# Norm sums as two float32r matmuls, and their place in the FFNs moved behind the fifth unit

## The edit

For the four folded norms other than `mix` (norms 1, 3, 5 and 7) the total is first split: ScalarE copies it to a float32r high half, VectorE subtracts that from the total for the low half, and TensorE sums the two over partitions by two float32r matmuls in one bank, in place of one float32 matmul. The halves use the space of `sq`. `ones` becomes a float32r tile, filled by way of `ident`. In the FFNs the sum moves from ahead of the fifth unit (u = 4) to behind it. ScalarE's copy stands at the head of `act_inverse`, VectorE's subtraction at the end of the additions in `dve_norm`.

```diff
+                self.parts = self.fold and name != "mix"
...
+        def act_total(act, n):
+            act.wait_ge(n.added, n.adds)
+            act.activation(total_part(0), n.total, ACT.Copy).then_inc(n.total_hi, 1)
+
+        def dve_total(dve, n):
+            dve.wait_ge(n.total_hi, 1)
+            dve.tensor_tensor(total_part(1), n.total, total_part(0).bitcast(F32), ALU.subtract).then_inc(n.total_lo, 1)
+
         def pe_stat(pe, n):
+            if n.parts:
+                pe.wait_ge(n.total_lo, 1)
+                for part in range(2):
+                    mm = pe.matmul(PS[:, STAT, :], ones[:, :], total_part(part), start=(part == 0), stop=(part == 1))
+                mm.then_inc(norm_summed, 1)
+                return
             pe.wait_ge(n.added, n.adds)
...
         def act_inverse(act, n):
+            if n.parts:
+                act_total(act, n)
...
             for k in range(1, n.adds + 1):
                 dve_add(dve, n, k)
+            if n.parts:
+                dve_total(dve, n)
...
             pe_first(pe, norm, u_up, 4, late=1 if norm is n_ffn2 else 0)
-            pe_stat(pe, norm)
             for u in range(4, 2 * FC):
                 pe.wait_ge(lo_done, u_up + u + 1)
                 if u >= 6 and u % 2 == 0:
                     pe.wait_ge(zs, z0 + u - 4)
                 pe_chunk(pe, (u_up + u) % RING, pair_bank(u // 2) + u % 2)
+                if u == 4:
+                    pe_stat(pe, norm)
```

More of the change, by code:

```diff
@@ L224, in build @@
         par = sb("par", [P, N_PARAMS])
-        ones = sb("ones", [P, P])
+        ones = sb("ones", [P, P], F32R)
         ident = sb("ident", [P, P])
@@ L231, in build @@
         sb("gap1", [P, 8])
+        with ExitStack() as scope:
+            sq_parts = sb("sq_parts", [P, 2, T], F32R, scope)
         sq = sb("sq", [P, 2, T])
@@ L324, in build @@
         const_done = sem("const_done")
+        ones_filled = sem("ones_filled")
         dve_self = sem("dve_self")
@@ L374, in __init__ @@
                 self.squared = sem(f"{name}_squared")
+                self.total_hi, self.total_lo = sem(f"{name}_total_hi"), sem(f"{name}_total_lo")
                 self.added = sem(f"{name}_added")
@@ L425, in dve_add, with total_part @@
                               ALU.add).then_inc(n.added, 1)
-        def pe_stat(pe, n):
+        def total_part(part):
+            return sq_parts[:, part, :]
+        def act_total(act, n):
[4 more added lines that the diff above has]
+            dve.tensor_tensor(total_part(1), n.total, total_part(0).bitcast(F32), ALU.subtract).then_inc(n.total_lo, 1)
+        def pe_stat(pe, n):
+            if n.parts:
[4 more added lines that the diff above has]
+                return
             pe.wait_ge(n.added, n.adds)
             if n.fold:
-                pe.matmul(PS[:, STAT, :], ones[:, :], n.total, start=True, stop=True).then_inc(norm_summed, 1)
+                pe.matmul(PS[:, STAT, :], ones[:, :].bitcast(F32), n.total, start=True, stop=True).then_inc(norm_summed, 1)
                 return
             for bank, cols in zip(n.banks, halves()):
-                pe.matmul(PS[:, bank, cols], ones[:, :], n.total[:, cols], start=True, stop=False)
+                pe.matmul(PS[:, bank, cols], ones[:, :].bitcast(F32), n.total[:, cols], start=True, stop=False)
             for k in range(n.adds + 1, KC - 1):
@@ L437, in pe_stat @@
                 for bank, cols in zip(n.banks, halves()):
-                    pe.matmul(PS[:, bank, cols], ones[:, :], sq[:, k % 2, cols], start=False, stop=False)
+                    pe.matmul(PS[:, bank, cols], ones[:, :].bitcast(F32), sq[:, k % 2, cols], start=False, stop=False)
             for half, (bank, cols) in enumerate(zip(n.banks, halves())):
                 pe.wait_ge(n.squared, KC + half)
-                pe.matmul(PS[:, bank, cols], ones[:, :], sq[:, (KC - 1) % 2, cols], start=False,
+                pe.matmul(PS[:, bank, cols], ones[:, :].bitcast(F32), sq[:, (KC - 1) % 2, cols], start=False,
                           stop=True).then_inc(norm_summed, 1)
@@ L446, in pe_warm @@
             for _ in range(count):
-                pe.matmul(PS[:, 0, 0:P], ones[:, :], ones[:, :], start=True, stop=True)
+                pe.matmul(PS[:, 0, 0:P], ones[:, :].bitcast(F32), ones[:, :].bitcast(F32), start=True, stop=True)
         def act_inverse(act, n):
+            if n.parts:
+                act_total(act, n)
             for half, cols in enumerate([slice(0, T)] if n.fold else halves()):
@@ L1585, in run @@
                     pool_lo(pool, u)
-            pool.memset(ones[:, :], 1.0 / D).then_inc(const_done, 1)
-            pool.memset(ident[:, :], 0.0).then_inc(const_done, 1)
+            pool.memset(ident[:, :], 1.0 / D).then_inc(ones_filled, 1)
+            pool.wait_ge(ones_filled, 1)
+            pool.tensor_copy(ones[:, :], ident[:, :]).then_inc(const_done, 1)
             pool.memset(epsc[:, :], EPS).then_inc(const_done, 1)
             pool.memset(strip[:, N_DIFF, 0:P], 0.0).then_inc(const_done, 1)
+            pool.wait_ge(const_done, 1)
+            pool.memset(ident[:, :], 0.0).then_inc(const_done, 1)
             pool.wait_ge(const_done, 4)
```

## The computation

```python
def rmsnorm(x, g):
    y = x * lax.rsqrt(jnp.mean(x * x, axis=-1, keepdims=True) + 1e-6)
    return y * g

def swiglu(x, w_in, w_out):
    gate, up = jnp.split(x @ w_in, 2, axis=-1)
    return (jax.nn.silu(gate) * up) @ w_out

# first block, x: (512, 1024)
h = rmsnorm(x, attn_pre_norm);  qkv = h @ w_qkv          # norm 1
x = x + rmsnorm(mix, attn_post_norm)
h = rmsnorm(x, ffn_pre_norm);   u = conv(h @ w_up)       # norm 3, first FFN
x = x + rmsnorm((gelu(gate) * val) @ w_down, ffn_post_norm)
# second block
h = x + 0.5 * swiglu(rmsnorm(x, ffn1_norm), ...)         # norm 5, second FFN
h = h + hybrid_mixer(rmsnorm(h, mix_norm), ...)          # norm 6
h = h + 0.5 * swiglu(rmsnorm(h, ffn2_norm), ...)         # norm 7, third FFN
return rmsnorm(h, final_norm)
```

## The kernel as it stood

| | |
|---|---|
| time, median of 3 | 1666.85 us (1666.65 to 1668.15) |
| profiled execution | 1666.49 us, its span 1664.7 us |
| TensorE matmul busy | 1637.8 us (98%) |
| VectorE busy | 694.1 us (42%) |
| ScalarE busy | 685.9 us (41%) |
| GpSimd busy | 753.7 us (45%) |
| mean granted TensorE clock | 0.995 |
| chain that ended last, by engine | PE 89%, DVE 5%, ACT 2% |

### One profiled run, no edit

How to read it: one execution, slowest core, us unless ns; L and a number is a source line. 1 busy time by engine, 2 the same in 40 slices (tenths; PEclk the granted TensorE clock), 3 DMA queues, 4 the chain that set the end, 5 groups by cost and what they waited for, 6 DMA issues and landing times.

```text
span 1664.7 us, 21265 instructions
## 1 busy us (share of the span) xinstructions
PE 1637.8 (98%) x8100; PEld 1353.9 (81%) x8100; DVE 694.1 (42%) x1399; ACT 685.9 (41%) x1213; POOL 753.7 (45%) x574
## 2 busy tenths in 40 slices
PE   9999999999999999999999999999999999999997
PEld 8777778888888888888888888888888888888886
DVE  7176754884444226312212224555673311112224
ACT  6366745543334234422222324566563422223322
POOL 7324334574445552644445552643113554444550
PEclk9999989999999999999999999999999999999999
DMA  5411102322322221322232222312002222222221
GB/s 203 145 51 51 39 14 101 102 96 94 102 93 97 101 91 62 114 101 100 90 102 95 95 102 89 102 65 78 26 27 89 89 101 92 99 102 90 100 101 51
DMA packets 42117, 147.37 MB, mean 89 GB/s; under 512 B 4768, under 2 KB 5152, under 8 KB 42016
## 3 DMA queue, kind: packets, MB, share of 16 engines
q1 hardware_dynamic: 40680, 143.39, 25.4%
q10 hardware_dynamic: 1336, 2.63, 0.5%
HBM read 142.84 MB, written 3.41 MB: 88 GB/s over the span
## 4 chain that ended last, share of the span: by engine, by line
PE 89%; DVE 5%; ACT 2%; issue 2%; DMA 1%; POOL 1%; DVEq 0%; ACTq 0%; POOLq 0%
PE PS L525 20%; PE PS L527 20%; PE PS L526 20%; PE PS L1092 5%; PE PS L1103 5%; PE PS L924 3%; PE PS L900 3%; PE PS L494 3%; PE PS L915 2%; PE PS L1778 1%; PE PS L501 1%; PE PS L547 1%; PE PS L549 1%; PE PS L548 1%; DVE L L1008 1%
## 5 line engine op out<-in xcount | busy, mean ns | idle before, releaser
L569 POOL TENSOR_TENSOR w_lo<-stage,w_hi 128x512 fp32r<-128x512 f32 x524 | 709.6, 1379 | 843.7 <-ACT w_hi L557 842.9
L557 ACT ACTIVATE w_hi<-stage 128x1024 fp32r<-128x1024 f32 x262 | 274.6, 1056 | 508.3 <-DMA stage<-in_weights 508.3
L525 PE MATMUL PS<-H_hi,w_hi 128*128 128x512 f32 x992 | 387.6, 391 | 0.4 <-DVE rcol L1282 0.4
L527 PE MATMUL PS<-H_hi,w_lo 128*128 128x512 f32 x992 | 385.9, 389 | 0.0
L526 PE MATMUL PS<-H_lo,w_hi 128*128 128x512 f32 x992 | 385.9, 389 | 0.0
L525 PEld LDWEIGHTS PS<-H_hi,w_hi 128*128 128x128 f32 x992 | 186.3, 188 | 40.0 <-issue 0.7
L526 PEld LDWEIGHTS PS<-H_lo,w_hi 128*128 128x128 f32 x992 | 186.2, 188 | 39.7 <-issue 1.0
L527 PEld LDWEIGHTS PS<-H_hi,w_lo 128*128 128x128 f32 x992 | 186.2, 188 | 38.5
L525 PE MATMUL PS<-A_hi,w_hi 128*128 128x512 f32 x528 | 205.6, 389 | 0.4 <-DVE A_lo L679 0.4
L526 PE MATMUL PS<-A_lo,w_hi 128*128 128x512 f32 x528 | 205.4, 389 | 0.0
L527 PE MATMUL PS<-A_hi,w_lo 128*128 128x512 f32 x528 | 205.4, 389 | 0.0
(11 more groups left out here) (224 smaller groups left out, 2058.5 us busy)
## 6 DMA issues: line engine op xcount, KB each, us to landing
stage<-in_weights SPq DMA_DIRECT2D x262, 512.0 KB, 3.2
out_t<-Y SPq DMA_DIRECT2D x8, 256.0 KB, 2.0
X<-in_x_t SPq DMA_DIRECT2D x3, 512.0 KB, 7.8
bias_line<-bias_line ACTq DMA_DIRECT2D x1, 1270.0 KB
strip<-bias_line ACTq DMA_DIRECT2D x1, 1024.0 KB, 5.1
stage<-in_weights SPq DMA_DIRECT2D x2, 256.0 KB, 4.5
V<-QF SPq DMA_DIRECT2D x4, 128.0 KB, 2.3
V<-QF SPq DMA_DIRECT2D x4, 127.8 KB, 2.3
```

Source lines behind the costliest of these rows:

```text
L525: pe.matmul(out, a, h_hi, start=first, stop=False, skip_group_check=skip)
L527: return pe.matmul(out, b, h_hi, start=False, stop=last, skip_group_check=skip)
L557: act.activation(w_hi[:, slot, :], stage[:, slot, :], ACT.Copy).then_inc(hi_done, 1)
L569: lo = pool.tensor_tensor(w_lo[:, slot, cols], stage[:, slot, cols], w_hi[:, slot, cols].bitcast(F32), ALU.subtract)
```

## Expected

The prediction took TensorE, busy 98% of the span, to bound the kernel. It added 14 us in the FFNs and 4.5 us at the first norm to 1666.85 us, giving 1685.4; forecast 1685 us, range 1678 to 1692.

## Timing with the edit

Run time went up by 1.4%.

The kernel became slower: 1689.96 us (1688.31 to 1691.18) against 1666.75 us, a ratio of 1.0143 (95% interval 1.0131 to 1.0155). The profiled execution's span went from 1664.7 to 1686.5 us, 21.8 us more; its mean granted TensorE clock from 0.995 to 0.991.

What follows compares the result with a forecast made beforehand.

Steps and rivals of the forecast that it cites:

- The main cause: In each FFN, behind the fifth unit: the sum starts a 5.8 us chain to the sixth unit with no matmuls hiding it.
- The cheaper sum: At the four norms: two float32r matmuls cost 0.46 us, not 0.97 or about 0.85; about 2.2 us back, two short waits included.
- The new copy and subtraction themselves (about 2.4 us) hide under the fifth unit: In the FFNs: splitting the total takes about 2.4 us, covered by the fifth unit's matmuls.
- TensorE idles about 5.3 us in each of three FFNs, net +4.7 us each: Behind the sum in each FFN: chain 5.8 us, of which the sum fills 0.46 us; +14 us in all.
- The wrong term: At the first norm: VectorE's delayed small copies end near 47 us, making evacuations and reciprocal's columns about 2.3 us late.
- +2.2: At the first norm: copy and subtraction put the sum at about 36.4 us, while TensorE is there at 34.28.

## Looking back

### Why the prediction was right, and where it was not

The prediction was 1685 us with a range of 1678 to 1692; the kernel took 1689.96 us (1666.75 before). Direction and main cause were right; one term was missed, one was wrong, and two sizes that mattered little were off.

- **The main cause.** In each FFN the sum stands in front of a chain that ends at the weights of the sixth unit (a unit is 128x1024 weights, worked off by 24 matmuls): logarithm and exponential, then the unit's high half on ScalarE, then its low half on GpSimd. Ahead of the fifth unit, that unit's 5.46 us of matmuls hid the chain; behind it nothing does. The prediction gave 5.3 us of idle time in each of three FFNs; the changed kernel shows 5.0 us, three times. With the move alone, and no split anywhere, the kernel took 1685.29 us against 1666.13; with the move alone undone it took 1668.53 us against the same; with the move kept and only the sixth unit's high half made ahead of the copy of the total, and so ahead of the chain, it took 1666.08 us against 1664.69. So the move is what cost, and it cost through the order of ScalarE's list.
- **The cheaper sum** was right: two float32r matmuls take 0.46 us (313.51 to 313.97 us with the chain hidden), where the float32 one took 0.97 or 0.85 us. With the chain hidden the FFNs are 0.4 to 1.0 us faster each than before, waits for the last addition included. "The new copy and subtraction themselves (about 2.4 us) hide under the fifth unit" was right as to the hiding; they took 1.35 us (309.50 to 310.85 us), and no row showed the 2.4 us.
- **The missed term.** The step "TensorE idles about 5.3 us in each of three FFNs, net +4.7 us each" priced idle time as idle time only. Behind each 5.0 us of idleness TensorE's granted clock was at its lower level, 1.2 GHz; in the first FFN nine matmuls took 3.75 instead of 2.05 us, 1.7 us more. With the idle time filled by 20 matmuls of no use, the sixth unit started just as late behind the sum and ran at the full clock, and the three FFNs gave back 1.6, 1.3 and 1.7 us, 4.6 in all. So an FFN cost 5.6 to 6.6 us and not 4.7. The Trainium skill, "TensorE: Matmul & The Clock Gate", "HAM oscillation — how this bites in real kernels", tells of the same for waits for a DMA: the wait drops the clock, and the work behind it starts cold. By that page the stall costs more than its length, and this case's trace agrees, with 1.7 us on 5.0.
- **The wrong term.** At the first norm the prediction took "+2.2" for the copy and the subtraction and another 2.3 us because VectorE's small copies, 10.3 us of them, would end near 47 us. The first was right (a wait of 2.0 us) and brought some 1.6 us of low clock that was not forecast; the second never came. The 32 copies took 2.5 us and ended at 41 us. Before the change seven of them each took some 1.26 us, as long as one low half on GpSimd, with which they took turns; after it the wider ones ran from 39.6 us on, when GpSimd's low halves ended at 39.8, and none of the 32 took more than 0.35 us. The delay was too large for another reason too: VectorE still stood idle 1.93 and 4.76 us ahead of the second and third chunk that it takes from PSUM, 6.7 us in all. The copies were 7.8 us shorter than forecast, so at their old length they would have delayed TensorE by about 1.1 us (an estimate from these rows) and not by 2.3. The first norm cost 3.4 us in all, not 4.5; with its sum whole again the turning of rstd started 3.5 us earlier.
- **The sum of it.** The prediction added up 14 us in the FFNs and 4.5 at the first norm, 18.5 in all. The spans of the profiled executions differ by 21.8 us: 18.4 in the FFNs, where 4.6 us of low clock were missed and the chain was 0.2 us shorter each time (5.59 us from the sum to the sixth unit instead of 5.8), and 3.4 at the first norm. The medians differ by 23.2 us, as the changed kernel's profiled execution was the shortest of its four. That the time still lay within the range is in part luck: the top of the range named no price for the clock, and the delay that did not come made up for a part of it.

### What to carry to other kernels

Before moving a small operation later in one engine's list, look for what other engines do only after it: a norm's sum that frees ScalarE also frees the weight conversions queued behind it, and those have a deadline of their own. If the operation must move, move the conversion out from behind it, to a place where it collides with nobody (between the squares and the inverse it cost nothing, ahead of the squares it slowed VectorE's folds and cost 5.7 us in the first two FFNs). Price a stall of 5 us on TensorE as the stall and the low-clock matmuls behind it (here 1.3 to 1.7 us), and don't carry a duration over to another time when another engine was at work beside it.

### What the runs showed of the hardware

**Turns between VectorE and GpSimd.** Before the change, from 28 us on, VectorE's small copies and GpSimd's low halves alternate. The 16 copies of one column, which came first, took 0.13 us each beside a low half; of the 16 wider ones seven lasted as long as a low half, 1.24 to 1.27 us, and between two such stood one of 0.15 us. VectorE and GpSimd before the change, 28.2 to 29.6 us:

```profile
28.05 2.78 DVE L1876 COPY O<-tab 4x3 f32<-4x3 f32 x5
```

```profile
26.98 3.83 POOL L569 TENSOR_TENSOR w_lo<-stage,w_hi 128x512 fp32r<-128x512 f32 x3 [3.84 <-ACT w_hi L557]
```

These five copies of two to four columns took 2.78 us; after the change, with GpSimd idle from 39.8 us on, all 32 copies took 2.51 us (38.62 to 41.13 us). The subtraction of the totals shows it too: 0.69 us with GpSimd idle (310.16 us in the changed kernel), 1.25 us beside a low half, in the kernel with the sixth unit's high half between squares and inverse:

```profile
308.87 1.25 DVE L446 TENSOR_TENSOR sq_parts<-conv,sq_parts 128x512 fp32r<-128x512 f32 x1 [0.70 <-ACT sq_parts L441]
```

The Trainium skill, "SBUF — State Buffer", "SBUF: two separate sides", calls the ports that the two share an exclusive lock, held for a whole instruction, which VectorE needs where it reads two inputs from SBUF or works in a two-port mode. The turns in this trace agree with it, for seven of the wider copies and the subtraction; that it is this lock, no run here isolates.

**Short waits and the clock.** A wait of 2.0 us at the first norm was followed by low-clock matmuls in the changed kernel and in two of the experiments; in two others waits of 2.3 and 2.4 us at the same place were not. With the high half ahead of the squares, a wait of 1.18 us in the first FFN was followed by them and one of 1.17 us in the second was not. So over these waits the length alone does not say whether the clock falls. Waits of 5.0 us were followed by it every time, in nine of nine.

**Low clock in attention.** The granted clock in 210 to 232 us is 0.77 in the profile of the kernel before and of the changed one, and 1.00 in that of the move alone. With no edit there, the stretch of attention that holds it, between the same two matmuls, took 202.9 us before (75.17 to 278.04 us) and 200.0 us with the move alone (75.20 to 275.20 us). That is 2.9 us on a single span, so single spans were compared by stages.
